# Scatter of expert results in a top-2-of-8 expert layer: gates moved from the one-hot weights to the results, which are split into high and low parts

### Which function is being tuned?

```python
def moe_swiglu(h, w_router, w_gu, w_down):
    logits = (h @ w_router).astype(jnp.float32)
    vals, idx = lax.top_k(logits, TOP_K)                 # TOP_K = 2
    gates = jax.nn.softmax(vals, axis=-1)
    combine = jnp.sum(jax.nn.one_hot(idx, N_EXPERTS, dtype=jnp.float32) * gates[..., None], axis=-2)
    y = jnp.zeros_like(h)
    for e in range(N_EXPERTS):                           # 8 experts, inner width 3584
        y = y + combine[..., e:e + 1].astype(h.dtype) * swiglu(h, w_gu[e], w_down[e])
    return y
```

### Which lines change?

For blocks 0 to 4 the one-hot rows are transposed without gates and kept in the rounded format (fp32r) that the dense layers use. Ten small matmuls and a VectorE reduction give each slot its gate, as a column. When an expert's results are there, ScalarE writes gate x result, rounded (`y_hi`), and VectorE writes gate x result minus that (`y_lo`). The scatter is then eight rounded matmuls per block, two for each output, in place of four float32 ones. Block 5 keeps the old form. Some small tiles move to other places in SBUF, and one small table (`slot_of`) is loaded at the start by GpSimd's queue.

```diff
@@ ScalarE: copies of the one-hot rows, and the high part
+            def split_results(b):
+
+                n = BLOCK0[b + 1] - BLOCK0[b]
+                a.wait_ge(slot_gated, 2)
+                a.activation(y_hi[0:n, :], y_blocks[b % 2][0:n, :], ACT.Copy, scale=slot_gates[0:n, b:b + 1])\
+                    .then_inc(y_hi_ready, 1)
...
+                if p == 0 and i in SCATTER_AT:
+                    a.wait_ge(y_ready, 2 * gb)
+                    split_results(SCATTER_AT[i])
@@ VectorE: gates
-            def gate_slots(i0, i1):
-                n = GROUP * GROUPS_AT[i0]
+            def gate_last_slots():
                 for t in range(NT):
-                    s = (slice(None), t, slice(SLOT0[i0], SLOT0[i1]))
-                    v.tensor_tensor(packed_gated[s].rearrange("p (e s) -> p e s", s=n),
-                                    packed[s].rearrange("p (e s) -> p e s", s=n),
-                                    bc(sorted_gates[:, 8 * t + i0:8 * t + i1], 2, n), ALU.mult)\
-                        .then_inc(onehot_ready, 1)
+                    v.tensor_scalar(last_gated[:, t, :], packed[:, t, SLOT0[NE - 1]:SLOT0[NE]],
+                                    sorted_gates[:, 8 * t + NE - 1:8 * t + NE], None, ALU.mult).then_inc(onehot_ready, 1)
+
+            def gates_by_slot():
+
+                v.wait_ge(gates_out, 1)
+                last = SPLIT_BLOCKS - 1
+                n = BLOCK0[last + 1] - BLOCK0[last]
+                for r, b0, b1 in ((P, 0, last), (n, last, last + 1)):
+                    by_expert = PS[0:r, 7, NE * b0:NE * b1].rearrange("p (b e) -> p b e", e=NE)
+                    link(v.tensor_tensor(by_expert, by_expert, slot_of[0:r, b0:b1, :], ALU.mult))
+                    v.tensor_reduce(slot_gates[0:r, b0:b1], by_expert, AX.X, ALU.add).then_inc(slot_gated, 1)
+                v.wait_ge(slot_gated, 2)
+
+            def split_results(b, nth):
+
+                n = BLOCK0[b + 1] - BLOCK0[b]
+                y = y_blocks[b % 2][0:n, :]
+                v.wait_ge(y_hi_ready, nth + 1)
+                v.scalar_tensor_tensor(out=y_lo[b % 2][0:n, :], in0=y, scalar=slot_gates[0:n, b:b + 1],
+                                       in1=y_hi[0:n, :].bitcast(f32), op0=ALU.mult, op1=ALU.subtract)\
+                    .then_inc(y_lo_ready, 1)
...
-            for run in RUNS:
-                gate_slots(*run)
+            gate_last_slots()
@@ TensorE: the scatter
-            def scatter_block(b, banks, halves=(0, 1)):
-                scatter([scat_weights(b, t) for t in range(NT)], y_blocks[b % 2], BLOCK0[b + 1] - BLOCK0[b], banks, halves)
+            def scatter_split(b, banks):
+
+                n = BLOCK0[b + 1] - BLOCK0[b]
+                parts = (y_hi, y_lo[b % 2])
+                for half in range(2):
+                    for t in range(NT):
+                        for k, y in enumerate(parts):
+                            ins = pe.matmul(bank(banks[2 * half + t]),
+                                            scat_blocks[b][0:n, t * P:(t + 1) * P],
+                                            y[0:n, half * COLS:(half + 1) * COLS], start=k == 0, stop=k == 1)
+                        ins.then_inc(scattered, 1)
@@ TensorE: transpose_scatters, in expert 1
+                for b in range(SPLIT_BLOCKS):
+                    s0, s1 = BLOCK0[b], BLOCK0[b + 1]
+                    for t in range(NT):
+                        ins = pe.matmul(PS[0:s1 - s0, 7, NE * b:NE * (b + 1)], packed[:, t, s0:s1],
+                                        sorted_gates[:, 8 * t:8 * t + NE], start=t == 0, stop=t == NT - 1)
+                ins.then_inc(gates_out, 1)
@@ TensorE: expert
                         elif i in SCATTER_AT:
-                            pe.wait_ge(y_ready, 2 * gb)
-                            scatter_block(SCATTER_AT[i], ADD_BANKS)
+                            pe.wait_ge(y_lo_ready, list(SCATTER_AT).index(i) + 1)
+                            scatter_split(SCATTER_AT[i], ADD_BANKS)
```

More of the change, by code:

```diff
@@ L135 @@
 MARKS = NT * len(RUNS)
+SPLIT_BLOCKS = len(BLOCK0) - 2
+SCATS = SPLIT_BLOCKS + NT
 GATHER_AT = {0: (1, 2), 1: (2, 4), 3: (4, 6), 5: (6, 8)}
@@ L289, in build, with rounded @@
         sb("slab", [P, 15 * PIECE])
+        arena = sb("arena", [P, 17696])
         def placed(name, shape, dt, k):
             return nc.alloc_sbuf_tensor_at(name, shape, dt, offset=SLAB + int(k * 4 * PIECE))
+        def rounded(name, n, o):
+            return nc.alloc_sbuf_tensor_at(name, [P, n], f32r, offset=SLAB + 4 * (15 * PIECE + o))
         ring = placed("ring", [P, RING, PIECE], f32, 0)
@@ L306, in build @@
         neg_half = sb("neg_half", [P, 26])
-        subln = sb("subln", [P, A_VD])
+        misc = arena[:, 17184:17440]
+        subln = misc[:, 0:A_VD]
+        rw = misc[:, 128:192].rearrange("p (c e) -> p c e", c=KC)
+        q_scale = misc[:, 192:256].rearrange("p (k t n) -> p k t n", k=2, t=NT)
+        rw_gained = arena[:, 17440:17696].rearrange("p (c n) -> p c n", c=KC)
+        slot_of = sb("slot_of", [P, SPLIT_BLOCKS, NE])
+        slot_gates = sb("slot_gates", [P, SPLIT_BLOCKS])
         sinks = sb("sinks", [P, 2, B_HEADS])
         small = sb("small", [P, 2, 32])
-        q_scale = sb("q_scale", [P, 2, NT, 16])
         k_rope = sb("k_rope", [P, NT, 68])
@@ L313, in build @@
         lam = sb("lam", [P, 8])
-        rw = sb("rw", [P, KC, NE])
-        rw_gained = sb("rw_gained", [P, KC, GROUP])
         gains = sb("gains", [P, N_GAINS])
@@ L320, in build @@
         ids_i = sb("ids_i", [1, NE], i32)
-        arena = sb("arena", [P, 17184])
         rope = arena[:, 0:288].rearrange("p (t n) -> p t n", t=NT)
@@ L347, in build @@
         onehot_gated = home(SLAB_HOMES + 1)[:, 0:NT * NE * CAP].rearrange("p (t e s) -> p t e s", t=NT, e=NE)
-        act_T = (arena[:, 0:768].rearrange("p (g n) -> p g n", g=NG),
-                 arena2[:, 0:768].rearrange("p (g n) -> p g n", g=NG))
+        act_T = (arena2[:, 0:768].rearrange("p (g n) -> p g n", g=NG),
+                 arena[:, 0:768].rearrange("p (g n) -> p g n", g=NG))
+        y_hi = rounded("y_hi", 1024, 0)
+        y_lo = (rounded("y_lo0", 1024, 7200), rounded("y_lo1", 1024, 3872))
         tokens_in = arena1[:, 1024:1024 + KC * 2 * CAP]
@@ L359, in build @@
         scatT_all = home(SLAB_HOMES + 2).rearrange("p (e n) -> p e n", e=NE)
-        scatT = rw_gained[:, :, :].rearrange("p c n -> p (c n)")
+        scatT = arena[:, 17440:17696]
         packed = arena1[:, 3584:3584 + NT * SLOT0[NE]].rearrange("p (t s) -> p t s", t=NT)
[L363 to L366, removed]
+        last_gated = arena1[:, 4928:5056].rearrange("p (t s) -> p t s", t=NT)
+        scat_blocks = [rounded(f"scat{b}", 256, o) for b, o in enumerate((1024, 17184, 8224, 16928, 17440))]
         y_exp = arena2[:, 768:1792]
@@ L370, in build @@
         gate = arena3[:, 0:1536].rearrange("p (g n) -> p g n", g=NG)
[L372 to L376, removed]
+        last_weights = (triu, ones)
         raw_gains = arena3[:, D:D + 4 * HD].rearrange("p (k d) -> p k d", k=4)
@@ L467, in build @@
         scat_ready = sem("scat_ready")
+        gates_out = sem("gates_by_slot_out")
+        slot_gated = sem("gates_by_slot")
+        y_hi_ready = sem("y_hi_ready")
+        y_lo_ready = sem("y_lo_ready")
         home_loaded = [sem(f"home_loaded{i}") for i in range(HOMES)]
@@ L598, in _ @@
             pool.dma_start(sinks[:, 0, :], A["l0_b_sinks"].partition_broadcast(P)).then_inc(early_loaded, 16)
-            pool.dma_start(rw[:, :, :], A["router_cols"]).then_inc(early_loaded, 16)
+            pool.dma_start(rw, A["router_cols"]).then_inc(early_loaded, 16)
+            pool.dma_start(slot_of[:, :, :], A["slot_of"]).then_inc(early_loaded, 16)
             pool.memset(rw_gained[:, :, :], 0.0).then_inc(padded, 1)
@@ L1030, in copy_scatters @@
             def copy_scatters():
[L1032 to L1040, removed]
+                for b in range(SPLIT_BLOCKS):
+                    if b % 2 == 0:
+                        a.wait_ge(scat_transposed, b // 2 + 1)
+                    n, o = BLOCK0[b + 1] - BLOCK0[b], 256 * (b % 2)
+                    a.activation(scat_blocks[b][0:n, :], bank(3 + b // 2)[0:n, o:o + 256], ACT.Copy)\
+                        .then_inc(scat_ready, 1)
                 for t in range(NT):
                     o = 256 + P * t
-                    ins = a.activation(scat_weights(5, t)[0:64, :], bank(5)[0:64, o:o + P], ACT.Copy)
-                ins.then_inc(scat_ready, 1)
+                    a.activation(last_weights[t][0:64, :], bank(5)[0:64, o:o + P], ACT.Copy).then_inc(scat_ready, 1)
+            def split_results(b):
[3 more added lines that the diff above has]
+                    .then_inc(y_hi_ready, 1)
             def copy_scatters_loop(p):
@@ L1074, in expert @@
                         a.wait_ge(scattered, per(scatters_before(p, i) + 4, e, 4))
-                        a.wait_ge(scat_ready, 4 * p + 4)
+                        a.wait_ge(scat_ready, SCATS + 4 * p)
```

(41 more changed lines are left out.)

### What does the profiler show before the change?

How to read it: one execution, slowest core, us unless ns; L and a number is a source line. 1 busy time by engine, 2 the same in 40 slices (tenths; PEclk the granted TensorE clock), 3 DMA queues, 4 the chain that set the end, 5 groups by cost and what they waited for, 6 DMA issues and landing times.

```text
span 1266.6 us, 21969 instructions
## 1 busy us (share of the span) xinstructions
PE 1211.9 (96%) x9348; PEld 590.8 (47%) x9348; DVE 526.7 (42%) x1091; ACT 331.5 (26%) x650; POOL 60.4 (5%) x86
## 2 busy tenths in 40 slices
PE   8978999999978999999999999999989999999986
PEld 6757888888767723333433333332323333333321
DVE  6977665555777521331331133232222141423313
ACT  7466555454756300120200011010010011101001
POOL 4310000000520000000000000000000000000000
PEclk9989999999989999999999999999999999999999
DMA  9403555554504799999999999999999999999995
GB/s 343 184 24 113 191 195 176 190 193 127 220 6 181 318 373 391 409 367 421 421 421 419 421 421 420 420 421 421 420 421 420 420 421 421 420 420 421 420 421 229
DMA packets 58664, 413.53 MB, mean 326 GB/s; under 512 B 6849, under 2 KB 6993, under 8 KB 9281
## 3 DMA queue, kind: packets, MB, share of 16 engines
q1 hardware_dynamic: 57744, 411.20, 80.1%
q0 software_dynamic: 528, 0.79, 0.5%
q10 hardware_dynamic: 288, 0.08, 0.0%
HBM read 411.00 MB, written 1.05 MB: 325 GB/s over the span
## 4 chain that ended last, share of the span: by engine, by line
PE 81%; DVE 6%; DMA 5%; ACT 3%; SPq 3%; issue 1%; DVEq 0%; ACTq 0%
PE PS L2279 36%; PE PS L2289 17%; PE PS L1784 7%; PE PS L1786 7%; PE PS L1785 7%; DMA homes<-in_expert_tiles 4%; SPq L510 3%; PE PS L2176 2%; PE PS L2198 2%; PE PS L1852 1%; PE PS L1897 1%; DMA ring<-in_dense_tiles 1%; DVE w_lo L1133 1%; ACT arena L750 1%; PE PS L1805 1%
## 5 line engine op out<-in xcount | busy, mean ns | idle before, releaser
L2279 PE MATMUL PS<-homes,arena 128*32 128x512 f32 x3888 | 425.3, 592 | 4.5 <-DVE arena L1689 3.2
L2279 PEld LDWEIGHTS PS<-homes,arena 128*32 128x32 f32 x3888 | 126.1, 110 | 296.1 <-issue 282.6
L2289 PE MATMUL PS<-homes,arena 128*32 128x512 f32 x1944 | 216.1, 593 | 8.8 <-DMA homes<-in_expert_tiles 8.8
L1682 DVE SCALAR_TENSOR_TENSOR arena<-arena,PS 64x256 f32<-64x256 f32 x126 | 52.1, 414 | 395.9 <-ACT arena L1068 393.9
L1068 ACT ACTIVATE arena<-PS 64x512 f32<-64x512 f32 x63 | 37.2, 591 | 491.0 <-PE PS L2279 491.0
L1784 PE MATMUL PS<-w_hi,hT_hi 128*128 128x512 f32 (+2 forms) x372 | 141.9, 382 | 7.7 <-DVE w_lo L1133 5.7
L1786 PE MATMUL PS<-w_hi,hT_lo 128*128 128x512 f32 (+2 forms) x372 | 139.3, 374 | 0.0
L1785 PE MATMUL PS<-w_lo,hT_hi 128*128 128x512 f32 (+2 forms) x372 | 139.2, 374 | 0.0
L2289 PEld LDWEIGHTS PS<-homes,arena 128*32 128x32 f32 x1944 | 61.3, 110 | 158.4 <-issue 135.0
L1133 DVE SCALAR_TENSOR_TENSOR w_lo<-ring,gains,w_hi 128x512 fp32r<-128x512 f32 (+3 forms) x152 | 98.6, 712 | 22.5 <-ACT w_hi L705 22.4
L705 ACT ACTIVATE w_hi<-ring,gains 128x512 fp32r<-128x512 f32 (+3 forms) x152 | 92.1, 680 | 45.0 <-PE PS L1786 41.9
(11 more groups left out here) (222 smaller groups left out, 961.1 us busy)
## 6 DMA issues: line engine op xcount, KB each, us to landing
homes<-in_expert_tiles SPq DMA_DIRECT2D x279, 1024.0 KB, 26.0
arena<-in_expert_tiles SPq DMA_DIRECT2D x57, 1024.0 KB, 26.0
ring<-in_dense_tiles SPq DMA_DIRECT2D x49, 1024.0 KB, 4.8
ring<-in_dense_tiles SPq DMA_DIRECT2D x6, 512.0 KB, 6.4
ring<-in_dense_tiles SPq DMA_DIRECT2D x2, 832.0 KB, 4.2
x_res<-in_x SPq DMA_DIRECT2D x2, 512.0 KB, 4.3
out<-x_res SPq DMA_DIRECT2D x4, 256.0 KB, 2.7
ring<-in_dense_tiles SPq DMA_DIRECT2D x2, 256.0 KB, 7.9
```

Of the source, the lines that this page charges most:

```text
L1682: ins = v.scalar_tensor_tensor(out=act_exp[64 * j:64 * (j + 1), g, :], in0=gate[0:64, g, c], scalar=1.0, in1=PS[0:64, GU_BANKS[k][g], c], ...
L2279: ins = pe.matmul(PS[GROUP * q:GROUP * (q + 1), GU_BANKS[k][g], :], xT[:, cc, o + g * GROUP:o + (g + 1) * GROUP], w[:, q * COLS:(q + 1) * ...
L2289: ins = pe.matmul(PS[GROUP * q:GROUP * (q + 1), 3 + g, :], tokens_T(k, c, q // 2, g), w[:, q * COLS:(q + 1) * COLS], start=k == 0 and c == ...
```

### How fast was the old version?

| | |
|---|---|
| time, median of 3 runs | 1268.84 us (1267.9 to 1273.83) |
| profiled execution: time, span | 1268.56 us, 1266.6 us |
| granted TensorE clock, mean of the span | 0.992 of full speed |
| busy: TensorE matmul, VectorE, ScalarE | 1211.9, 526.7, 331.5 us |
| expert weights: 336 pieces of 1 MB | median 26.0 us from issue to landing |
| scatter matmuls (line 2198), all six blocks | 48 records, 592 ns median for one |

### Did it help?

Change in run time: -0.23%.

The kernel after takes 1265.49 us (median of 20 runs, 1261.51 to 1270.97 us), the kernel before 1268.82 us (20 runs): ratio 0.9977, 95% interval 0.9968 to 0.9986, so 3.3 us less. The profiled execution took 1267.48 us, span 1265.7 us.

A forecast was written before the change was run, and what follows sets the result against it. The saturated expert-weight stream was taken to set the end, so TensorE's net 7.8 us (9.3 less 1.5) would become waiting; 1268.84 - 0.8 gave 1268.0 us, range 1263.0 to 1271.0 us.

The forecast's parts named there:

- Within 0.5%: Whole kernel: the outcome class forecast for the time against the kernel before, given a chance of 0.83.
- TensorE sheds about 7.8 us net: Scatters of five blocks: 18.5 us down to 9.2 us, about 9.3 us less, minus 1.5 us for ten gate products.
- The split on ScalarE and VectorE delays nothing: Before each changed scatter: about a microsecond per block, done some 20 us before TensorE gets there, so nothing waits.
- The weight stream sets the end, and the shed TensorE time becomes waiting: From about 560 us on: DMA share 1.01, so 7.8 us becomes waiting and the end moves less than a microsecond.
- The strongest way to the other side: Saturated stretch: stream paced by freeing of buffers, whole 7.8 us reaches the end, 1261.0 us; faster had chance 0.12.
- What would move the end is only the stretch before saturation, where the change does nearly nothing: Before about 560 us: only this stretch could move the end; the first scatter starts later, at 653.80 us.

### Why was the prediction right in its outcome and wrong in its reason for the small rest?

The forecast was 1268.0 us, 0.8 us below the time before, with a range of 1263.0 to 1271.0 us; measured was a fall of 3.3 us to 1265.5 us, ratio 0.9977 (0.9968 to 0.9986). "Within 0.5%" and the range held.

- *TensorE sheds about 7.8 us net.* Right in kind, but mis-sized: 5.8 us by the rows. A scatter of a block went from 3.70 us to 2.11 us, 8.0 us over five blocks and not 9.3: the sum set eight starts at 0.23 us (1.84 us) against a span up to the last end. The ten small gate products took 2.19 us and not the estimated 1.5 us.
- *The split on ScalarE and VectorE delays nothing.* Right: the two passes took 1.15 and 1.28 us and were done 15 us (the forecast said some 20 us) before TensorE asked for them.
- *The weight stream sets the end, and the shed TensorE time becomes waiting.* Right, and shown in both directions. In the change itself TensorE's waits for weights rose from 34.3 to 38.5 us. With 13 us of TensorE's work left out of the kernel before (scatters cut to 64 columns) the time stayed at ratio 1.0003 (0.9993 to 1.0013) while its waits for weights grew by 14.4 us; with the scatters of the kernel after issued twice, so that the saving was gone, its time stayed at 0.998 (0.9969 to 0.9991) of the kernel before, and its waits for weights fell from 38.5 to 22.8 us. The strongest way to the other side that was named, a stream paced by the freeing of buffers (1261 us), is out by the same two runs.
- *What would move the end is only the stretch before saturation, where the change does nearly nothing.* This is the step that failed. It took the rate of the saturated stream as given, and the change altered it: it also allocates the arena (a large SBUF tile, in lines that the shortened diff leaves out) at another place, and with it three of the eighteen weight buffers move from 192 bytes past a multiple of 256 onto a multiple of 256. The 8 KB packets of the stream became 312.7 instead of 314.2 ns long on average, and a 1 MB piece landed every 2.507 instead of 2.519 us. Over the 275 pieces behind piece 60 that rate is worth 3.3 us, an estimate from the two rates; the landings of the two profiles show 2.6 us there.

So the main cause of the measured outcome is this shift of weight buffers within 256 bytes and not the new scatter: with 64 bytes of padding ahead of the arena and nothing else changed, the kernel before ran at ratio 0.9969 (0.9956 to 0.9982), with the whole arena moved at 0.9981 (0.9972 to 0.999), both at the change's own 2.507 to 2.508 us a piece. The small table that the change also loads, which shifts the weights in device memory, gave 1.0003 (0.9992 to 1.0013).

So the outcome was forecast from the right mechanism, the saturated stream, but that the rest stayed small was luck: the same kind of shift, made for the fifteen other buffers, was worth 0.73%, which is beyond "within 0.5%".

What stays open is a TensorE saving's worth in a kernel whose buffers are all well placed: with the slab on a multiple of 256 the kernel before ran at 0.9927 (0.9903 to 0.9952), its last weights landed 11.4 us earlier (1.7 us of them already at the first piece), and the stream still ended last, but TensorE's waits for weights were down from 34.3 to 13.0 us. The new scatter was not tried on top of that.

### What carries over to other kernels?

Where a transfer stream is saturated, a saving on an engine that waits for it can be worth nothing (here 13 us of TensorE's work were), and whatever touches the stream's rate is worth its share of the whole saturated stretch: read a diff for moved allocations before its arithmetic, and compare landing times piece by piece, since a rate shows as a lead that grows evenly. When a small gain agrees in sign with what an edit was made for, put the saved work back once; if the gain stays, it has another cause. Try the start of heavily filled SBUF buffers on a multiple of 256 bytes: here two pads of 128 bytes were worth more than twice the change.

### What did the runs show of the hardware?

In this kernel the rate of the saturated load of 8 KB rows into SBUF depended on where the rows start in their partition. With fifteen of eighteen buffers on a multiple of 256 bytes, 99% of the packets took 309 ns and the core loaded 426 GB/s; with the three others there, 53% and 422 GB/s (312.7 ns mean); with none, 26% and 420 GB/s (314.2 ns). With all eighteen at 192 past a multiple it was 7% and 420 GB/s (314.5 ns).

The Trainium skill, in "DMA: Bandwidth & Descriptors", section "How a descriptor splits into AXI transactions", says that a descriptor that does not start on 256 bytes begins with a transaction from the boundary below, whose unused leading bytes cost beats of 32 bytes. By that rule, an estimate from the page applied here to the start in SBUF, a row of 256 beats has 4 more at a start of 128 and 6 more at 192, and the mean of the kernel before, the kernel after and the run with the slab on 256 would be 314.2, 313.0 and 310.2 ns, worked out from the floor of 309 ns. The measured means were 314.2, 312.7 and 309.8 ns.

The direction holds, but the size does not follow the count of beats. With all eighteen buffers at 192 the rule gives 316.2 ns, and 314.5 ns were measured. In the kernel before the packets around the landings of the three arena buffers, at 192, took 314.1 ns (each packet counted to the weight piece that landed next) and the others, at 128, 314.2 ns; with the three at 96 they took 314.3 ns. And a misplaced row does not always pay: with only the three arena buffers misplaced, 95% of the packets around their landings were at 309 ns, and their mean of 310.0 ns was hardly above the 309.8 ns of the well placed ones. Yet three well placed buffers among fifteen misplaced ones had 99% of their packets at 309 ns. How the length of a packet comes about when aligned and shifted ones are in flight together was not settled.

TensorE's load in the scatters did not change the packets: with a block's scatter cut from 3.70 to 1.10 us they took 314.1 ns (314.2 before), and with the split scatter issued once or twice 312.7 ns.

At the end of the kernel, where TensorE waits for each of the last weights, its granted clock fell to the lower level within the last scatter in some executions and not in others: the same eight records of the last scatter took 3.71 us in three of the nine profiles and 4.61 to 6.16 us in the other six. What decides it was not looked into; the edits of this study did not touch that code.
